# Attention worked in pairs of heads, tokens ahead of the gain in the load queue, the shared values projected like the keys, and one semaphore for two expert weight slots

**Profiler page.** How to read it: one execution, slowest core, us unless ns; L and a number is a source line. 1 busy time by engine, 2 the same in 40 slices (tenths; PEclk the granted TensorE clock), 3 DMA queues, 4 the chain that set the end, 5 groups by cost and what they waited for, 6 DMA issues and landing times.

```text
span 736.1 us, 8272 instructions
## 1 busy us (share of the span) xinstructions
PE 624.4 (85%) x2948; PEld 393.5 (53%) x2948; DVE 253.3 (34%) x590; ACT 215.9 (29%) x451; POOL 48.9 (7%) x65
## 2 busy tenths in 40 slices
PE   2899999999999999999899895299999998777730
PEld 2788888566666666878777675133333332222210
DVE  3413212466754553333562345411111111111135
ACT  4314232556544553344222132011111111111102
POOL 3010000000000000000000010110101010000035
PEclk9999999999999999999999896589999999999995
DMA  7595232101000003322239947379999999999966
GB/s 278 189 356 202 88 111 86 57 29 30 28 29 30 28 30 101 108 92 86 86 108 392 386 169 288 138 284 407 410 410 410 410 410 410 410 410 410 411 238 228
DMA packets 47461, 161.67 MB, mean 220 GB/s; under 512 B 6545, under 2 KB 7729, under 8 KB 47425
## 3 DMA queue, kind: packets, MB, share of 16 engines
q1 hardware_dynamic: 40176, 139.69, 50.1%
q0 software_dynamic: 4624, 13.11, 4.8%
q10 hardware_dynamic: 2624, 8.39, 2.9%
HBM read 150.13 MB, written 15.24 MB: 225 GB/s over the span
## 4 chain that ended last, share of the span: by engine, by line
PE 70%; DMA 17%; DVE 6%; issue 2%; ACT 2%; SPq 1%; POOL 1%; POOLq 0%; ACTq 0%
PE bank L944 53%; PE wide L944 13%; DMA raw<-moe_w 11%; DMA x<-x_in 3%; PE wide L1056 2%; PE bank L959 1%; DMA xg<-h_d,ismall 1%; DMA h_d<-h 1%; SPq L305 1%; DMA y_g<-y_d,ismall 1%; PE bank L1182 1%; DVE hid L896 1%; DVE hid L894 1%; DVE hidT L901 1%; DVE w_lo L618 1%
## 5 line engine op out<-in xcount | busy, mean ns | idle before, releaser
L944 PE MATMUL bank<-raw,xT 128*64 128x512 f32 x512 | 118.4, 603 | 20.2 <-DMA raw<-moe_w 19.0
L618 DVE TENSOR_TENSOR w_lo<-raw_pre,w_hi 128x1024 fp32r<-128x1024 f32 x50 | 61.0, 1223 | 147.5 <-ACT w_hi L426 147.5
L944 PE MATMUL bank<-w_hi,hT_hi 128*128 128x512 f32 (+1 forms) x256 | 104.6, 409 | 3.4 <-DVE w_lo L618 3.4
L944 PE MATMUL bank<-w_lo,hT_hi 128*128 128x512 f32 (+1 forms) x256 | 97.3, 380 | 0.0
L944 PE MATMUL bank<-w_hi,hT_lo 128*128 128x512 f32 (+1 forms) x256 | 97.3, 380 | 0.0
L944 PEld LDWEIGHTS bank<-raw,xT 128*64 128x64 f32 x512 | 37.0, 139 | 98.6 <-issue 97.0
L426 ACT ACTIVATE w_hi<-raw_pre 128x1024 fp32r<-128x1024 f32 x50 | 52.6, 1056 | 122.5 <-PE bank L944 92.6
L944 PEld LDWEIGHTS bank<-w_hi,hT_hi 128*128 128x128 f32 x256 | 48.8, 190 | 33.4 <-issue 25.0
L944 PE MATMUL wide<-raw,hidT 128*64 128x512 f32 x256 | 58.5, 598 | 8.3 <-DVE hidT L901 8.3
L894 DVE TENSOR_TENSOR hid<-bank,sg 128x256 f32<-128x256 f32 x16 | 6.8, 425 | 139.8 <-ACT sg L567 139.8
L944 PEld LDWEIGHTS bank<-w_hi,hT_lo 128*128 128x128 f32 x256 | 48.8, 190 | 9.5
(11 more groups left out here) (183 smaller groups left out, 818.9 us busy)
## 6 DMA issues: line engine op xcount, KB each, us to landing
raw<-moe_w SPq DMA_DIRECT2D x192, 512.0 KB, 16.4
raw_pre<-pre_w SPq DMA_DIRECT2D x50, 512.0 KB, 3.3
y_d<-y_sb ACTq DMA_DIRECT2D x32, 192.0 KB, 5.6
y_d<-zeros POOLq DMA_DIRECT2D x1, 4608.0 KB, 23.5
x<-x_in SPq DMA_DIRECT2D x4, 512.0 KB, 8.6
biasB<-diag_d SPq DMA_DIRECT2D x1, 2048.0 KB, 25.7
x<-x_in SPq DMA_DIRECT2D x1, 2048.0 KB, 16.0
h_d<-h ACTq DMA_DIRECT2D x4, 512.0 KB, 4.6
```

The lines of the kernel that those rows point to most:

```text
L618: dve.tensor_tensor(w_lo[s][:, :], raw_pre[s][:, :], w_hi[s][:, :].bitcast(f32), ALU.subtract).then_inc(lo_done, 1)
L944: return pe.matmul(dst, lhsT, rhs, start=first, stop=last)
```

**Timings so far.**

| what | value |
|---|---|
| median of 3 runs | 738.69 us (735.8 to 738.88) |
| the profiled execution's own time | 737.97 us |
| its span, from first to last instruction | 736.1 us |
| PE busy | 624.4 us, 85% of the span |
| DVE, ACT, POOL busy | 253.3, 215.9, 48.9 us |
| moved by DMA | 161.67 MB, mean 220 GB/s |

**Change tried.**

1. Attention works in 32 windows, one per query tile of a pair of heads: `UNITS` is reordered, both score matmuls are issued together, the value matmuls of the two heads alternate, and the gate's two half steps of a window stand behind the scores and behind the first head's transposes. Four score buffers and three `pT` buffers replace three and two; `oT_hi` and `oT_lo` are written once per pair for 128 partitions.
2. At the start the gain is loaded as one row of 4 KB ahead of token tile 1; PE multiplies a row of ones with it into the two PSUM banks `wide`, from where `norm` reads it. The identity is loaded after token tile 1. The squares go to SBUF instead of `wide`. POOL splits pieces 0 and 1.
3. The shared values are computed features first, like the keys (24 matmuls of 512 columns), copied to `vaT`, and transposed by PE (4 transposes) after branch B's values, with one more evacuation by ACT.
4. Two neighbouring expert slots share a semaphore, and PE waits once for both.

```diff
-sc = at("sc", [P, 3, 512], f32, Z + 92)
-pT = at("pT", [P, 2, 512], f32, Z + 98)
+sc_ab = [[at(f"sc_a{j}", [P, 256], f32, Z + 92 + (0, 2, 4, 5)[j]) for j in range(4)],
+         [at(f"sc_b{j}", [P, 512], f32, Z + (92, 94, 96, 0)[j]) for j in range(4)]]
+pT_ab = [[at(f"pT_a{j}", [P, 256], f32, Z + 98 + j) for j in range(3)],
+         [at(f"pT_b{j}", [P, 512], f32, Z + (98, 100, 2)[j]) for j in range(3)]]
+dump = at("dump", [P, D], f32, Z + 76)
+one_row = at("one_row", [1, P], f32, Z + 68)
+vaT = at("vaT", [P, S], f32, Z + 92)
...
+TWOS = (RAW + 1) // 2
...
-raw_in = [sem(f"raw_in{j}") for j in range(RAW)]
+raw_in = [sem(f"raw_in{j}") for j in range(TWOS)]
...
+one_ok, gain_ps, pool_lo, va_ps, va_ok = sem("one_ok"), sem("gain_ps"), sem("pool_lo"), sem("va_ps"), sem("va_ok")
...
-    eng.wait_ge(raw_in[n % RAW], 16 * (n // RAW + 1))
+    eng.wait_ge(raw_in[n // 2 % TWOS], 32 * (n // 2 // TWOS + 1))
...
-UNITS = [(pr, g, i) for pr in range(8) for g in range(2) for i in range(NT)]
+UNITS = [(pr, i, g) for pr in range(8) for i in range(NT) for g in range(2)]
 NU = len(UNITS)
+NW = NU // 2
...
-    pr, g, i = UNITS[u]
+    pr, i, g = UNITS[u]
+    sc, pT = sc_ab[pr // 4][u % 4], pT_ab[pr // 4][u % 3]
...
-    return pr, g, i, head, q, k, bias, v, (i + 1 - k0) * P
+    return pr, g, i, head, q, k, bias, v, (i + 1 - k0) * P, sc, pT
...
-    sp.dma_start(cst[:, 0:P], cst_in[:, 0:P]).then_inc(cst_in_s[0], 16)
-    sp.dma_start(gain[:, :], gains[0].partition_broadcast(P)).then_inc(gain_in, 16)
+    sp.dma_start(gain[0:1, :], gains[0:1]).then_inc(gain_in, 16)
...
+        if i == 1:
+            sp.dma_start(cst[:, 0:P], cst_in[:, 0:P]).then_inc(cst_in_s[0], 16)
...
-    sp.wait_ge(o_lo, 16)
-    sp.wait_ge(o_hi, 16)
+    sp.wait_ge(o_lo, 8)
+    sp.wait_ge(o_hi, 8)
...
-        sp.dma_start(raw[n % RAW][:, :], moe_w[NP * g + p, k]).then_inc(raw_in[n % RAW], 16)
+        sp.dma_start(raw[n % RAW][:, :], moe_w[NP * g + p, k]).then_inc(raw_in[n // 2 % TWOS], 16)
...
+    pool.memset(one_row[:, :], 1.0).then_inc(one_ok, 1)
+    pool.wait_ge(one_ok, 1)
...
+    for s in range(2):
+        pool.wait_ge(hi_done, s + 1)
+        pool.tensor_tensor(w_lo[s][:, :], raw_pre[s][:, :], w_hi[s][:, :].bitcast(f32), ALU.subtract).then_inc(pool_lo, 1)
+        pool.wait_ge(pool_lo, s + 1)
...
-        act.activation(wide[:, :], x[:, i, :], ACT.Square, accum_out=ss[:, 4 * n + i:4 * n + i + 1]).then_inc(sumsq, 1)
+        act.activation(wide[:, :] if n else dump[:, :], x[:, i, :], ACT.Square, accum_out=ss[:, 4 * n + i:4 * n + i + 1]).then_inc(sumsq, 1)
...
-        act.activation(va[:, 2 * q:2 * q + 2, :], bank[1][:, 256 * q:256 * q + 256].rearrange("p (a n) -> p a n", a=2),
-                       ACT.Copy).then_inc(qkv_ev, 1)
+        act.activation(vaT[:, 256 * q:256 * q + 256], bank[1][:, 256 * q:256 * q + 256], ACT.Copy).then_inc(qkv_ev, 1)
...
+    act.wait_ge(va_ps, 1)
+    act.activation(va[:, :, :], bank[6].rearrange("p (a n) -> p a n", a=NT), ACT.Copy).then_inc(va_ok, 1)
...
+    def soft(u):
+        pr, g, i, head, _, _, _, _, nk, sc, _ = unit(u)
+        act.wait_ge(s_ok, u + 1)
+        act.activation(sc[:, 0:nk], sc[:, 0:nk], ACT.Exp, scale=-1.0, bias=att[:, 0, u:u + 1],
+                       accum_out=att[:, 1, u:u + 1]).then_inc(p_ok, 1)
+        if pr < 4:
+            act.activation(att[:, 2, u:u + 1], nsink[:, 8 + head:9 + head], ACT.Exp, scale=-1.0,
+                           bias=att[:, 0, u:u + 1]).then_inc(es_ok, 1)
+    def pT_evac(u):
+        nk, pT = unit(u)[8], unit(u)[10]
+        act.wait_ge(pt_ps, u + 1)
+        act.activation(pT[:, 0:nk], bank[6][:, 0:nk], ACT.Copy).then_inc(pt_ok, 1)
+    for w in range(NW + 5):
+        if w < NW:
+            soft(2 * w)
+        if 1 <= w < NW + 1:
+            pT_evac(2 * w - 2)
+        if w < NW:
+            soft(2 * w + 1)
+        if w >= 5 and (w - 5) % 4 == 0:
+            pr = (w - 5) // 4
+            act.wait_ge(o_ps, pr + 1)
+            act.activation(tiles(oT_hi[:, pr, :]), tiles(bank[7])[:, :, ::-1], ACT.Copy).then_inc(o_hi, 1)
+        if 1 <= w < NW + 1:
+            pT_evac(2 * w - 1)
+        if w % 4 == 0 and 0 < w <= NW:
+            p = P_GATE + 3 + w // 4
...
-        dve.scalar_tensor_tensor(out=dst, in0=x[:, i, :], scalar=rstd[:, 4 * n + i:4 * n + i + 1], in1=gain[:, :],
+        dve.scalar_tensor_tensor(out=dst, in0=x[:, i, :], scalar=rstd[:, 4 * n + i:4 * n + i + 1], in1=gain[:, :] if n else wide[:, :],
...
-    dve.wait_ge(gain_in, 16)
+    dve.wait_ge(gain_ps, 1)
...
-        if i >= 2:
-            pre_lo(i - 2, i - 2)
...
+    dve.wait_ge(pool_lo, 2)
+    dve.sem_inc(lo_done, 2)
...
+    def scores(u):
+        pr, g, i, head, _, _, bias, _, nk, sc, _ = unit(u)
+        dve.wait_ge(s_ps, u + 1)
+        if u >= 4:
+            dve.wait_ge(pt_ps, u // 2 * 2 - 2)
+        dve.tensor_tensor_reduce(out=sc[:, 0:nk], in0=bank[4 + u % 2][:, 0:nk], in1=bias, scale=-0.125,
+                                 scalar=nsink[:, 8 + head:9 + head] if pr < 4 else 3.0e38, op0=ALU.add, op1=ALU.min,
+                                 accum_out=att[:, 0, u:u + 1]).then_inc(s_ok, 1)
+    def normal(u):
+        pr, nk, sc = unit(u)[0], unit(u)[8], unit(u)[9]
+        dve.wait_ge(p_ok, u + 1)
+        if pr < 4:
+            dve.wait_ge(es_ok, u + 1)
+            link(dve.tensor_tensor(att[:, 1, u:u + 1], att[:, 1, u:u + 1], att[:, 2, u:u + 1], ALU.add))
+        link(dve.reciprocal(att[:, 3, u:u + 1], att[:, 1, u:u + 1]))
+        dve.tensor_scalar(sc[:, 0:nk], sc[:, 0:nk], att[:, 3, u:u + 1], None, ALU.mult).then_inc(pn_ok, 1)
+    for w in range(NW + 5):
+        for g in range(2):
+            if w < NW:
+                scores(2 * w + g)
+        for g in range(2):
+            if w < NW:
+                normal(2 * w + g)
+        if w >= 5 and (w - 5) % 4 == 0:
+            pr = (w - 5) // 4
+            dve.wait_ge(o_hi, pr + 1)
+            dve.tensor_tensor(tiles(oT_lo[:, pr, :]), tiles(bank[7])[:, :, ::-1],
+                              tiles(oT_hi[:, pr, :].bitcast(f32)), ALU.subtract).then_inc(o_lo, 1)
+        if w % 4 == 0 and 0 < w <= NW:
+            p = P_GATE + 3 + w // 4
...
+        if 13 <= w < 33 and (w - 13) % 16 < 4:
+            gate_bias(0, (w - 13) // 16, (w - 13) % 16)
...
+    pe.wait_ge(one_ok, 1)
+    pe.wait_ge(gain_in, 16)
+    for h in range(2):
+        ins = mm(wide[:, 512 * h:512 * h + 512], one_row[:, :], gain[0:1, 512 * h:512 * h + 512], True, True)
+    ins.then_inc(gain_ps, 1)
...
+    for b in range(2):
...
+            if b == 0 and kt % 4 == 0:
+                pe.wait_ge(pool_lo, kt // 4 + 1)
+            ins = three(bank[b][:, :], wpiece(kt // 4, 4, kt % 4, slice(b * P, b * P + P)), hT(kt, slice(0, S)), kt == 0, kt == KT - 1)
+            if kt % 2:
+                ins.then_inc(pe_steps, 1)
...
+    for i in range(NT):
+        ins = pe.transpose(bank[6][:, i * P:(i + 1) * P], vaT[:, i * P:(i + 1) * P], ident)
+    ins.then_inc(va_ps, 1)
...
+    pe.wait_ge(va_ok, 1)
+    def p_T(u):
+        nk, sc = unit(u)[8], unit(u)[9]
+        pe.wait_ge(pn_ok, u + 1)
+        ge(pe, pt_ok, u)
+        for kt in range(nk // P):
+            ins = pe.transpose(bank[6][:, kt * P:(kt + 1) * P], sc[:, kt * P:(kt + 1) * P], ident)
+        ins.then_inc(pt_ps, 1)
+    for w in range(NW + 2):
+        if w < NW:
+            ge(pe, s_ok, 2 * w)
+            for g in range(2):
+                _, _, _, _, q, k, _, _, nk, _, _ = unit(2 * w + g)
+                mm(bank[4 + g][:, 0:nk], q, k, True, True).then_inc(s_ps, 1)
+            q, i = w // 4, w % 4
+            if i == 0:
...
+            if q == 4:
...
+            step_T((P_GATE + q) % SPLIT, q % 4, i, hT, KT, bank, kks=(0,))
+        if 1 <= w < NW + 1:
+            p_T(2 * w - 2)
+        if w < NW:
+            step_T((P_GATE + q) % SPLIT, q % 4, i, hT, KT, bank, kks=(1,))
+        if w >= 2:
+            pr, _, i, _, _, _, _, _, nk, _, _ = unit(2 * w - 4)
+            vals = [unit(2 * w - 4 + g)[7] for g in range(2)]
+            pTs = [unit(2 * w - 4 + g)[10] for g in range(2)]
+            pe.wait_ge(pt_ok, 2 * w - 2)
+            if i == 0:
+                ge(pe, o_lo, pr)
...
+                for g in range(2):
+                    ins = mm(bank[7][64 * g:64 * g + 64, i * P:(i + 1) * P], vals[g][kt], pTs[g][:, kt * P:(kt + 1) * P],
+                             kt == 0, kt == nk // P - 1)
+            if i == NT - 1:
                 ins.then_inc(o_ps, 1)
+        if 1 <= w < NW + 1:
+            p_T(2 * w - 1)
...
+    pe.wait_ge(o_lo, 8)
...
-            for g in range(2):
-                landed(pe, raw_of(p, g, q))
+            landed(pe, raw_of(p, 0, q))
...
-            for g in range(2):
-                landed(pe, raw_of(p, g, 4 + f))
+            landed(pe, raw_of(p, 0, 4 + f))
```

More of the change, by code:

```diff
@@ L664, in _ @@
             dve.wait_ge(zero_st, 16)
-            for u in range(NU + 8):
-                if u < NU:
-                    pr, g, i, head, _, _, bias, _, nk = unit(u)
```

(50 more changed lines are left out.)

41 lines of the change are left out of this document (removed).

**After the run.** Faster: a run takes 4.8% less time than it did.

The changed kernel takes 701.82 us (median of 4 runs, 701.42 to 702.53), against 738.52 us for the kernel before beside it: a ratio of 0.952, 95% interval 0.950 to 0.954. The forecast was 696.0, between 688.5 and 708: the direction and the range held, and the gain was 5.8 us smaller than forecast. The time lies above the 689 to 701 that the prediction gave to its own case. The profiled execution took 702.53 us, with a span of 700.7.

The account below looks back on a forecast made before the run. The prediction took PE to bound attention and DMA to be at its limit in the experts. Its terms, -36.3 - 2.2 - 5.4 + 0.6 + 1.4 = -41.9, against 737.97 gave 696.0 us, range 688.5 to 708.

Parts of the forecast that it names:

- its own case: Whole kernel: PE bound with small DVE losses, 696.0 us, between 689 and 701; chance 0.63.
- attention: Attention stage: from 153.97 to 117.7 us, 36.3 less, with 56.0 for branch A, 60.4 for B, 1.3 exposed.
- start: Before the shared keys: earlier token tile 1 (1.1, bounds 0 and 1.5) and POOL's splitting, together -2.2 us.
- shared keys and values: Shared values ahead of attention: 24 long matmuls at 5.46 us replace 96 short ones at 10.84, -5.4 us.
- transposes of the values: Before attention: 4 transposes (0.44 us) after branch B's values and one more ACT evacuation, +0.6 us.
- stall before the second query block: Pieces 6 to 8 queue behind tables, zeros and gate bias: new PE stall of +1.4 us, bounds 0 and 4.
- behind attention, semaphores among it: Experts: 96 fewer PE waits bring 0, and whatever is saved ahead should reach the end in full.
- PE's side of attention: PE's work per attention window, both heads' score and value matmuls overlapping: 2.13 + 0.65n; pairs of A 13.2 us, B 15.1.
- rivals in which either overlap fails: Attention on PE: row halves of scores don't overlap, 705 us, chance 0.15; column halves of values don't, 708, chance 0.08.
- what is late next: Softmax loop of DVE and ACT: 13.4 us per pair of A, just above PE's 13.2; in B PE stays slower.
- its own sign of being wrong: Attention: the prediction is wrong if PE waits for DVE in branch B too.
- rival of a softmax loop that bounds both branches: Attention: DVE and ACT waits add 1 us per window; pairs 15.5 and 16.5, total about 707 us; chance 0.12.

Follow-up runs that it names:

- lo_halves: Changed kernel, each DVE weight splitting inside attention cut in two halves in windows 2 and 3 of a pair, the one at attention's start moved to window 2: 692.9 us.
- vals_apart: Changed kernel, value matmuls of a window issued one head after the other instead of in turn: 701.73 us.
- zeros_later: Changed kernel, POOL's write of the zero region issued after the bias tables have landed instead of before: 701.22 us.
- only_sems: Kernel before, with nothing but the shared semaphore of two weight slots and half as many of PE's waits in the experts: 737.66 us, ratio 1.000.
- lo_later: Changed kernel, DVE's splitting of a weight piece two windows later in DVE's list than ACT's copy of it: 696.15 us.
- gain_rep: Changed kernel, identity and gain replicated to 128 partitions loaded ahead of token tile 1 as before, no matmuls for the gain: 704.5 us.
- pool_lo: Changed kernel, the eight splittings of weight pieces inside attention made by POOL and not by DVE: 698.4 us.
- dve_split: Changed kernel, weight pieces 0 and 1 split by DVE as before and not by POOL: 703.98 us.

**Why the prediction was right, and where it was wrong.**

Set against the profiled execution, by its own terms:

| term | forecast | measured |
|---|---|---|
| attention | -36.3 | -28.4 (153.97 to 125.53) |
| start | -2.2 | -3.9 (24.29 to 20.40) |
| shared keys and values | -5.4 | -5.0 (18.37 to 13.37) |
| transposes of the values | +0.6 | +0.6 |
| stall before the second query block | +1.4 | +0.8 |
| behind attention, semaphores among it | 0 | +0.6 |

The measured terms sum to -35.3, the spans differ by 35.4. That the total came within 1% is in part luck: attention missed by 7.9 us, and the start gave 1.7 and the stall 0.6 of that back. The range held because it was drawn to take in the rivals.

**PE's side of attention was right.** Both overlaps that it took are there. Rows overlap completely (0.64 against 0.63 us), so the allowance of one weight load per score pair was too much; the Trainium skill's some 4 ns per added tile ("TensorE: Matmul & The Clock Gate", Part 3, Measured speedup vs the span model) is nearer, with 7 ns here. Columns overlap at 0.22 us per n for both heads; the rule of the same page (The mechanism) that loads overlap only between row groups would, as the prediction read it, have made that 0.44, and the trace does not bear it out. The rivals in which either overlap fails are refuted.

**The failed step is "what is late next".** Attention took 125.5 us, outside the 115 to 121 that the prediction asked for, and its own sign of being wrong came true: in branch B too PE waits, 5.0 us for ACT's evacuations, which are late because DVE is. The prediction added the splitting and `oT_lo` to a *sum* over the four windows of a pair, 1.8 us of extras in 13.4, and set branch B down as PE's because its longest window has 1.4 us to spare. Both go by averages. The splitting stands in one window, the one with n = 1, ahead of the next scores, where PE's own work is shortest; and it waits for ACT's copy, which the new order puts last in ACT's list, 1.3 us that were in no sum. So a pair of A cost 14.8 and a pair of B 15.7. The rival of a softmax loop that bounds both branches came near in size (15.5 and 16.5), but it is not the loop as such: with the splitting two windows later B runs at PE's pace. In `lo_halves` attention takes 117.96 us, near the forecast's 117.7, though the parts differ: 53.7 up to branch B's first scores (177.48), where 56.0 were forecast for A, and 64.3 behind them, where 61.7 were. Two small sums are off besides: 1.22 and 0.68 make 1.9 and not 1.8, and pairs of 15.5 and 16.5 cost 11.6 us more than the forecast's attention and not 10.

**The start was mis-sized, and one step of it was wrong.** The prediction let token tile 1 decide ("tile 1's arrival is later in the chain") and the gain's two matmuls be hidden. In the changed kernel the chain leads through the gain and these matmuls to the first norm at 7.79; tile 1 is no longer on it. In the nine profiled executions with the new load order that tile's square starts anywhere from 5.66 (`vals_apart`) to 7.52 (`zeros_later`), and the keys of these two start at 20.43 and 20.52. So the bound of 1.5 us, which came from tile 1, did not apply. With the gain replicated again the chain goes through tile 1 again, and the keys come 1.5 us later; with the splitting back on DVE 1.4 later. That is 2.9 of the 3.9. Another 0.6 lies between executions of one and the same start: `only_sems`, whose start is that of the kernel before, has its square at 9.72 and its keys at 23.68.

**The shared values** were right. The 0.4 us that the row lacks are PE's slow beginning: keys and values lost 13.37 - 48 x 0.2274 = 2.5 us against full pace, the keys alone 7.53 - 5.46 = 2.1 before. In the changed kernel matmuls start 0.43 us apart until 24.8 and 0.23 behind it; in `lo_later`, with the same start, until 22.4. They start 0.42 apart too in the stretch of `gain_rep` with the granted clock at 0.52, so the lower clock level is the likely reason, but the windows view gives 1.00 for 20.40 to 24.80, and it stays open.

**The stall** is there in the changed kernel, and the zero writes delay the pieces behind it, as said; its size was half. It is marginal: from execution to execution it is 0.88 (`pool_lo`), 0.68 (`lo_later`) or nothing (`vals_apart`), with the landing of the last of the queued pieces: 55.81 in the changed kernel, about 53.7 in `vals_apart`.

**The semaphores** cost and bring nothing, as forecast. The 0.6 us behind attention are not explained; that stretch alone ranges from 448.3 (`vals_apart`) to 452.5 us (`dve_split`) among kernels that do not differ in it. A candidate that no run tests is the clock: between attention and 380 us, windows of 3.4 us with a granted clock of 0.50 to 0.51 begin at 325.3 and 373.1 in the changed kernel, at 319.8, 347.1 and 367.5 in `lo_later`, and only at 371.8 in `vals_apart`.

**What to carry to other kernels.**

When an engine gets slack from a change, do not compare sums per stage or per pair: write each engine's list for the shortest window, with what stands ahead of the instruction that the bound engine waits for, and whom that waits for. Work with late due times (here the splitting, two pairs ahead of its use) belongs behind the urgent work and in a window where its input has long been done; moving it brought 5.7 us (6.0 in attention) without removing an instruction; halving it and clearing the start made attention 1.6 us shorter again. Matmuls of half height or half width of different heads should be issued in alternation.

**What the runs showed of the hardware.**

- An idle POOL is not free for DVE: a subtraction of 128x1024 took 2.37 us on POOL (1.22 on DVE), and a DVE add or multiplication in SBUF issued meanwhile stood still to its end (1.76 us for one of 0.16), while reciprocals and subtractions with an input in PSUM ran at their usual length. POOL's splitting gained 1.4 us at the start, where DVE's work beside it was of the second kind.
- PE overlaps matmuls of different column halves across three instructions in order: head by head n = 2 cost nothing extra, n = 4 0.49 us.
- A short idle time of PE can cost more than itself: after 1.59 us the granted clock went to the 1.2 GHz level for some 3.5 us in two of the six profiled executions with this wait, 1.6 us more, and not in the changed kernel's own. In `pool_lo` it fell to 0.57 behind a wait of 1.65 us.
